# Wide products: the first attention's values and the mixing take 512 moving columns, and the final weights' broadcast waits for the last down columns

## Chip, cores and metric

One core of one Trainium2 chip runs the whole program in one launch. The metric is the device time in microseconds (us) of that core, as a median of timed runs. Before the change it is 448.3 us, median of 3 runs (447.51 to 448.79).

## What is computed

One decoder layer on 256 tokens of width 1024, all in fp32: two gated attentions side by side, a cross-attention over 256 memory tokens, and a mixture of 32 experts of which each token uses two.

```python
h = rmsnorm(x)
q_a,k_a,v_a | q_b,k_b,v_b | gate_a | gate_b = h @ w_in      # 1024 x 4352
a = moba_attention(q_a, k_a, v_a)    # 8 heads of 64, causal at 256 tokens
b = swa_attention(q_b, k_b, v_b)     # 8 query heads, 2 key heads, window 128
merged = sigmoid(g_a) * (a @ moba_out_w) + sigmoid(g_b) * (b @ swa_out_w)
x = x + merged @ mix_out_w           # "mixing", 1024 x 1024
x = x + cross_attention(rmsnorm(x), rmsnorm(mem), wq, wkv, wo)
x = x + hier_moe(rmsnorm(x), ...)    # 32 experts: silu(x wg) * (x wu) then wd
return rmsnorm(x) * final_norm_g
```

## The kernel before

**Projections.** Every weight matrix of the dense part is cut into chunks of 256 output columns, and each chunk into two halves of four blocks of 128 rows (`both_halves`, tables `halves` and `kinds`). Half g (512 KB) goes through a ring: SyncE loads it into one of three slots of `w_raw` (`load_half`, L367), ScalarE rounds it to `w_hi` (`split_hi`, L622), VectorE makes the remainder `w_lo` (`split_lo`, L871), and TensorE takes both. SP refills a raw slot when `split_lo` of the half three before is done, ScalarE rewrites a `w_hi` when TensorE is through with the half three before (`half_done`). TensorE forms each product in three matmuls of the reduced type fp32r: high by high, high by low and low by high, in the function `product` (L1292, L1293, L1294). The expert products are plain fp32.

**Orientation.** `half_chunk` decides per kind which operand stands in the array and which moves. For queries, keys and gates the weights stand and the 256 tokens move. For `va`, `vx`, `mix` and `xo` 128 tokens stand and the chunk's 256 weight columns move, with the two token tiles in the two halves of one bank `PJ[c % 2]` ("proj" in the rows). The names in a row come in no fixed order of the two operands.

```python
if kind in ("va", "vx", "mix", "xo"):
    op = product(ps[:, j * T:(j + 1) * T], xcol, W, start, stop)
```

A chunk's first half waits until the chunk two before has been read out of its bank. A half is 4 blocks x 2 tiles x 3 = 24 matmuls of 256 moving columns. The `va` chunks are c = 4 and 5, the last under no attention work. `evacuate` on ScalarE writes `va` (L631), each chunk by itself. `mix` has four chunks, between `kx` chunk 0 and `kx` chunk 1. After each of them VectorE adds the bank to the residual `xres` (`add_residual`, L1018), and TensorE transposes 256 columns of `xres` (`transpose_residual`, L1270) for the next norm: units 0 to 2 after mix chunks 1 to 3, unit 3 after the `kx` chunk. ScalarE and VectorE make `h2T_hi` and `h2T_lo` from a unit (`unit_hi` L612, `unit_lo` L862).

**Order of work.** There is no scheduler. Each engine's program is written out in its order, and semaphores join them. SyncE's queue also carries the prefetch of the first experts: `load_first(9)` and `load_first(10)` (1 MB each) stand between the loads of mix halves 2 and 3, and 4 and 5, and the first of them waits for `mg_lo`, the last part of the merged rows.

**Experts.** 24 slots of 1 MB hold expert weights. A load waits until TensorE has used the slot (`chunk_used`) or until the dense part has left the memory under it. The last group of four experts is loaded in smaller pieces (`load_last`, L416). Its last chunk comes as two transfers of 256 columns (`last_in[11]`, then `last_cols_in`), taken by `down_last_columns` (L1646).

**The end.** ScalarE issues the load of `fin_g` (L828), a broadcast of the final norm's 1024 weights to 128 partitions, 512 KB, on its own queue right behind its copy of the last `y0_sb` (L819). VectorE needs it for `fin_half` (L1254).

## Time and profile before

| | |
|---|---|
| median of 3 runs | 448.3 us (447.51 to 448.79) |
| the profiled execution's own time | 449.94 us |
| its span, first to last instruction | 448.2 us |
| TensorE matmul busy | 407.3 us, 91% of the span |
| VectorE, ScalarE, GpSimd busy | 189.2, 156.1, 39.1 us |
| DMA moved | 139.53 MB, mean 311 GB/s |

The profile is one execution. Busy time of an engine says how long it worked, and not that the end waited for it. For that there is the chain that ended last, followed back from the last instruction to what released each step. Matmuls overlap, so the time that one costs in a stream is the distance between starts, and not its own duration.

### The profile page before, as it was taken

How to read it: one execution, taken by the hardware profiler on the slowest of the kernel's cores; microseconds unless marked ns; L12 is line 12 of the kernel's file. 1: busy time of each engine (PE TensorE's matmuls, PEld its weight loads, DVE VectorE, ACT ScalarE, POOL GpSimd, SP SyncE). 2: the span in 40 equal slices, each digit the busy share in tenths (PEclk: the TensorE clock that was granted, in tenths of full speed). 3: DMA queues.
4: the chain of work that ended last, by engine and by line, in shares of the span. 5: the costliest groups of instructions: out<-in, count | busy, mean ns of one | idle time of the engine just before them, and what ended most of it. 6: DMA issues, size and time to landing. Idle time of an engine off the chain costs nothing.

```text
span 448.2 us, 8050 instructions
## 1 busy us (share of the span) xinstructions
PE 407.3 (91%) x3276; PEld 309.5 (69%) x3276; DVE 189.2 (42%) x353; ACT 156.1 (35%) x303; POOL 39.1 (9%) x80
## 2 busy tenths in 40 slices
PE   8989999999999999999999989899879838758994
PEld 7989999999999999999899635344333313313632
DVE  3574676677557965654654411121211102102113
ACT  6544554566438744465835310100000100001013
POOL 4010222422200000000400200000000000000000
PEclk9999999999999999999999999999998969959999
DMA  7879775766784678696399999999999999999993
GB/s 233 266 197 297 245 236 189 231 199 196 250 273 139 217 240 285 198 356 192 125 360 374 367 424 419 421 421 422 420 421 423 421 422 422 423 422 407 407 368 126
DMA packets 57236, 139.53 MB, mean 311 GB/s; under 512 B 5334, under 2 KB 40182, under 8 KB 47990
## 3 DMA queue, kind: packets, MB, share of 16 engines
q1 hardware_dynamic: 56848, 138.31, 83.2%
q10 hardware_dynamic: 358, 0.80, 0.5%
q8 instruction: 21, 0.34, 0.3%
q14 instruction: 9, 0.07, 0.1%
HBM read 138.06 MB, written 1.05 MB: 310 GB/s over the span
## 4 chain that ended last, share of the span: by engine, by line
PE 73%; DMA 15%; SPq 6%; ACT 2%; DVE 2%; issue 1%; DVEq 0%; POOL 0%; ACTq 0%
PE proj L1292 13%; PE proj L1293 12%; PE proj L1294 12%; DMA moe_pair<-in_expert_w_up_dram 12%; PE proj L1585 8%; SPq L377 5%; PE score L1540 4%; PE score L1608 4%; PE proj L1566 2%; DMA mem_raw<-in_mem_dram 2%; PE attno L1657 2%; PE attno L1372 1%; PE probt L1292 1%; PE probt L1294 1%; PE probt L1293 1%
## 5 line engine op out<-in xcount | busy, mean ns | idle before, releaser
L871 DVE TENSOR_TENSOR w_lo<-w_raw,w_hi 128x1024 fp32r<-128x1024 f32 x64 | 78.5, 1229 | 44.8 <-ACT w_hi L622 44.5
L622 ACT ACTIVATE w_hi<-w_raw 128x1024 fp32r<-128x1024 f32 x64 | 67.7, 1059 | 38.1 <-PE proj L1294 20.2
L1292 PE MATMUL proj<-hT_hi,w_hi 128*128 128x256 f32 x232 | 67.5, 291 | 2.5 <-DVE w_lo L871 2.1
L1585 PE MATMUL proj<-moe_pair,moe_x 128*32 128x512 f32 x384 | 50.7, 674 | 18.9 <-DMA moe_pair<-in_expert_w_up_dram 18.9
L1293 PE MATMUL proj<-hT_lo,w_hi 128*128 128x256 f32 x232 | 65.6, 283 | 0.0
L1294 PE MATMUL proj<-hT_hi,w_lo 128*128 128x256 f32 x232 | 65.6, 283 | 0.0
L1210 DVE TENSOR_TENSOR moe_x<-score,gains_moe 128x256 f32<-128x256 f32 x32 | 13.6, 425 | 93.7 <-PE score L1540 93.7
L815 ACT ACTIVATE hid<-proj 128x256 f32<-128x256 f32 x8 | 3.1, 384 | 138.7 <-PE proj L1585 115.3
L1292 PEld LDWEIGHTS proj<-hT_hi,w_hi 128*128 128x128 f32 x232 | 44.4, 191 | 6.4 <-issue 4.5
L1585 PEld LDWEIGHTS proj<-moe_pair,moe_x 128*32 128x32 f32 x384 | 13.1, 121 | 47.0 <-issue 45.9
L1293 PEld LDWEIGHTS proj<-hT_lo,w_hi 128*128 128x128 f32 x232 | 44.4, 192 | 0.0
L1294 PEld LDWEIGHTS proj<-hT_hi,w_lo 128*128 128x128 f32 x232 | 44.4, 191 | 0.0
L1540 PEld LDWEIGHTS score<-sel,xg 128*128 128x128 f32 x256 | 30.4, 192 | 10.3 <-issue 10.3
L1540 PE MATMUL score<-sel,xg 128*128 128x128 f32 x256 | 32.1, 278 | 0.7 <-DVE sel L1179 0.7
L534 POOL TENSOR_TENSOR rnorm<-mean_eps,mhalf 128x1 f32<-128x1 f32 x10 | 5.7, 584 | 303.2 <-DVE mean_eps L847 303.2
L1608 PE MATMUL score<-moe_pair,hidT 128*32 128x512 f32 x240 | 27.4, 595 | 3.3 <-ACT hidT L817 3.3
L550 POOL TENSOR_SCALAR scores<-scores,rinv 128x128 f32<-128x128 f32 (+1 forms) x32 | 21.2, 680 | 66.1 <-DVE rinv L909 66.1
L1608 PEld LDWEIGHTS score<-moe_pair,hidT 128*32 128x32 f32 x240 | 7.0, 109 | 18.6 <-issue 13.9
L648 ACT ACTIVATE scores<-scores,nmax 128x128 f32<-128x128 f32 (+1 forms) x32 | 14.2, 445 | 13.4 <-DVE sink_arg L896 7.6
L1292 PE MATMUL proj<-w_hi,mgT_hi 128*128 128x256 f32 x64 | 18.3, 286 | 0.0
L1294 PE MATMUL proj<-w_hi,mgT_lo 128*128 128x256 f32 x64 | 18.1, 283 | 0.0
L1293 PE MATMUL proj<-w_lo,mgT_hi 128*128 128x256 f32 x64 | 18.1, 283 | 0.0
(293 smaller groups left out, 770.5 us busy)
## 6 DMA issues: line engine op xcount, KB each, us to landing
moe_pair<-in_expert_w_down_dram SPq DMA_DIRECT2D x27, 1024.0 KB, 25.9
moe_pair<-in_expert_w_gate_dram SPq DMA_DIRECT2D x24, 1024.0 KB, 18.9
moe_pair<-in_expert_w_up_dram SPq DMA_DIRECT2D x24, 1024.0 KB, 20.9
w_raw<-in_w_in_dram SPq DMA_DIRECT2D x33, 512.0 KB, 4.4
moe_pair<-in_expert_w_gate_dram SPq DMA_DIRECT2D x16, 512.0 KB, 10.7
moe_pair<-in_expert_w_up_dram SPq DMA_DIRECT2D x16, 512.0 KB, 10.9
moe_pair<-in_expert_w_down_dram SPq DMA_DIRECT2D x10, 512.0 KB, 6.2
w_raw<-in_xattn_wkv_dram SPq DMA_DIRECT2D x8, 512.0 KB, 3.8
```

What stands on the lines that cost most here:

```text
L377: sp.dma_start(slots[s][:].unsqueeze(1), src).then_inc(moe_in[s], 16)
L550: pool.tensor_scalar(scores[:, j % 2, hh, cols], scores[:, j % 2, hh, cols], rinv[:, j % 2, i:i + 1], 1.0, ALU.mult, ALU.mult).then_inc(s_ ...
L622: act.activation(w_hi[g % NS][:], w_raw[:, g % NW], ACT.Copy).then_inc(hi_done, 1)
L648: act.activation(scores[:, b, hh, cols], scores[:, b, hh, cols], ACT.Exp, bias=nmax[:, b, tt, hh:hh + 1], accum_out=rsum[:, b, i:i + 1]).t ...
L871: dve.tensor_tensor(w_lo[g % NS][:], w_raw[:, g % NW], w_hi[g % NS][:].bitcast(F32), ALU.subtract)\
L1210: dve.tensor_tensor(moe_x[:, pair], SC[u % 2][:, 0:2 * P].rearrange("p (k s) -> p k s", k=2), gains_moe[:, u // 2, pair].unsqueeze(2) .bro ...
L1292: pe.matmul(ps, a[0], b[0], start=start, stop=False, skip_group_check=True)
L1293: pe.matmul(ps, a[0], b[1], start=False, stop=False, skip_group_check=True)
L1294: return pe.matmul(ps, a[1], b[0], start=False, stop=stop, skip_group_check=True)
L1540: op = pe.matmul(SC[k // 2 % 2][:, (k % 2) * P:(k % 2 + 1) * P], xg[:, t, k * P:(k + 1) * P], sel[:, t].rearrange("p e s -> p (e s)"), sta ...
L1585: op = pe.matmul(PJ[0][e * WIN:(e + 1) * WIN, :].rearrange("p (j f) -> p j f", j=2), moe_x[:, k % 4, e * WIN:(e + 1) * WIN], pair[:].rearr ...
L1608: return pe.matmul(SC[half][e * WIN:(e + 1) * WIN, :], hidT[:, kt, e * WIN:(e + 1) * WIN], weights, start=kt == 0, stop=kt == KF - 1)
```

## The change

Three edits. (1) The two `va` chunks, and each pair of `mix` chunks, are cut in another way: four quarters of two row blocks and 512 columns in place of four halves of four row blocks and 256 columns. A quarter is as large as a half (512 KB) and goes through the same ring. TensorE takes it in a new function `wide_quarter`: 2 blocks x 2 token tiles x 3 = 12 matmuls of 512 moving columns, each token tile into a whole bank of its own: `va` into the pair PO, mix columns 0 to 511 into PO, and 512 to 1023 into the pair SC ("attno" and "score" in rows). (2) What follows from it: `va` is read out once, at its end; the residual is added in two steps of two adds; transposes of units 0 and 1 stand after the sixth and eighth mix quarter, units 2 and 3 after the `kx` chunk; waits on the PJ banks skip the wide kinds (`bank_user_before`); two waits of TensorE on constants move ahead of `va`. (3) The issue of the `fin_g` load waits on ScalarE for `last_in[11]`, the first half of the last down columns.

```diff
@@ tables
+    def wide_quarters(w, col):
+        return [w[:, i * 2:(i + 1) * 2, col:col + 2 * CW] for i in range(4)]
...
-        halves += both_halves(win, c * CW)
+        if kinds[c] == "va":
+            halves += wide_quarters(win, c * CW) if kinds.count("va") == 1 else []
+        else:
+            halves += both_halves(win, c * CW)
...
+        VA_BANKS = PO
+        MIX_BANKS = (PO, SC)
@@ SyncE, load_half
-                sp.dma_start(w_raw[:, g % NW], halves[g]).then_inc(w_in_sem[g % NW], 16)
+                raw = w_raw[:, g % NW]
+                if kinds[g // 2] in WIDE:
+                    raw = raw.rearrange("p (a b) n -> p a (b n)", a=2)
+                sp.dma_start(raw, halves[g]).then_inc(w_in_sem[g % NW], 16)
@@ ScalarE
+            def evacuate_values():
+                act.wait_ge(half_done, 2 * last["va"] + 2)
+                for t in range(TT):
+                    act.wait_ge(rs_done, t + 1)
+                    act.activation(va[:, t], VA_BANKS[t][:], ACT.Copy, scale=rnorm[:, 0, t:t + 1]).then_inc(ev_act, 1)
...
             for m in range(4):
                 step(at["mix"] + m)
-                if m:
-                    unit_hi(X2_NORM, h2T_hi, m - 1)
+                if m >= 2:
+                    unit_hi(X2_NORM, h2T_hi, m - 2)
             step(last["kx"])
+            unit_hi(X2_NORM, h2T_hi, 2)
             unit_hi(X2_NORM, h2T_hi, 3)
...
             expert_quad(more * 2 + 3, GU_CHUNKS - 2)
+            act.wait_ge(last_in[MOE_CHUNKS - 1], 16)
             act.dma_start(fin_g[:], final_norm_g...).then_inc(fin_in, 16)
@@ VectorE
+            def add_mixed(banks, col):
+                for t in range(TT):
+                    dst = xres[:, t, col:col + 512]
+                    dve.tensor_tensor(dst, dst, banks[t][:], ALU.add).then_inc(ev_dve, 1)
...
-            for c in range(at["mix"], last["mix"] + 1):
+            for d in range(2):
+                c = at["mix"] + 2 * d
                 step(c)
-                dve.wait_ge(half_done, 2 * c + 2)
-                add_residual(PJ[c % 2], (c - at["mix"]) * CW)
-                if c > at["mix"]:
-                    unit_lo(X2_NORM, h2T_hi, h2T_lo, c - at["mix"] - 1)
+                if d:
+                    unit_lo(X2_NORM, h2T_hi, h2T_lo, 0)
+                step(c + 1)
+                dve.wait_ge(half_done, 2 * c + 4)
+                add_mixed(MIX_BANKS[d], d * 512)
+            unit_lo(X2_NORM, h2T_hi, h2T_lo, 1)
             step(last["kx"])
+            unit_lo(X2_NORM, h2T_hi, h2T_lo, 2)
             unit_lo(X2_NORM, h2T_hi, h2T_lo, 3)
@@ TensorE
+            def wide_quarter(g, banks, hi, lo, ready=None):
+                kind, b = kinds[g // 2], g % NS
+                i = (g - 2 * at[kind]) % 4
+                pe.wait_ge(lo_done, g + 1)
+                if ready is not None:
+                    pe.wait_ge(ready, i + 1)
+                W = [w[b][:].rearrange("p (a b) n -> p a (b n)", a=2) for w in (w_hi, w_lo)]
+                for k in range(2):
+                    X = (hi[:, 2 * i + k], lo[:, 2 * i + k])
+                    for t in range(TT):
+                        op = product(banks[t][:], [v[:, t * P:(t + 1) * P] for v in X], [w[:, k] for w in W],
+                                     i == 0 and k == 0, i == 3 and k == 1)
+                op.then_inc(half_done, 1)
...
-            for m in range(4):
-                chunk(at["mix"] + m, mgT_hi, mgT_lo, mg_lo, 0, 2)
-                if m:
-                    transpose_residual(NT_BANKS, m - 1, evac_count(at["mix"] + m - 1))
+            M = 2 * at["mix"]
+            for g in range(M, M + 4):
+                wide_quarter(g, MIX_BANKS[0], mgT_hi, mgT_lo, mg_lo)
+            for g in range(M + 4, M + 8):
+                wide_quarter(g, MIX_BANKS[1], mgT_hi, mgT_lo)
+                if g % 2:
+                    transpose_residual(NT_BANKS, (g - M - 4) // 2, evac_count(at["mix"] + 1))
             chunk(last["kx"], memT_hi, memT_lo)
+            transpose_residual(NT_BANKS, 2, evac_count(last["mix"]))
             transpose_residual(NT_BANKS, 3, evac_count(last["mix"]))
```

What TensorE does around the end of the mixing. Before, the last matmuls of mix chunk 1, the transposes of unit 0, and the first matmuls of mix chunk 2:

```order
L1292 MATMUL proj<-w_hi_72,mgT_hi 128x256
L1293 MATMUL proj<-w_lo_75,mgT_hi 128x256
L1294 MATMUL proj<-w_hi_72,mgT_lo 128x256
L1270 MATMUL probt<-ident,xres 128x128 x4
L1292 MATMUL proj<-w_hi_70,mgT_hi 128x256
L1293 MATMUL proj<-w_lo_73,mgT_hi 128x256
L1294 MATMUL proj<-w_hi_70,mgT_lo 128x256
```

Now, the end of the sixth mix quarter, the same transposes, and the start of the seventh:

```order
L1325 MATMUL score<-w_hi_71,mgT_hi 128x512
L1326 MATMUL score<-w_lo_74,mgT_hi 128x512
L1327 MATMUL score<-w_hi_71,mgT_lo 128x512
L1303 MATMUL probt<-ident,xres 128x128 x4
L1325 MATMUL score<-w_hi_72,mgT_hi 128x512
L1326 MATMUL score<-w_lo_75,mgT_hi 128x512
L1327 MATMUL score<-w_hi_72,mgT_lo 128x512
```

The matmuls are twice as wide and half as many, and the first transposes stand two quarters later than they stood in halves.

What VectorE does in the mixing (`w_lo` rows are the splits of coming halves, `xres` rows the residual adds, `h2T_lo` rows the units). Before, from the second split under mix chunk 0:

```order
L871 TENSOR_TENSOR w_lo_75<-w_raw,w_hi_72 128x1024
L1018 TENSOR_TENSOR xres<-xres,proj 128x2x256
L871 TENSOR_TENSOR w_lo_73<-w_raw,w_hi_70 128x1024
L871 TENSOR_TENSOR w_lo_74<-w_raw,w_hi_71 128x1024
L1018 TENSOR_TENSOR xres<-xres,proj 128x2x256
L862 SCALAR_TENSOR_TENSOR h2T_lo<-probt,gains,h2T_hi 128x256 x2
L871 TENSOR_TENSOR w_lo_75<-w_raw,w_hi_72 128x1024
L871 TENSOR_TENSOR w_lo_73<-w_raw,w_hi_70 128x1024
L1018 TENSOR_TENSOR xres<-xres,proj 128x2x256
```

Now, from the same split:

```order
L895 TENSOR_TENSOR w_lo_75<-w_raw,w_hi_72 128x1024
L895 TENSOR_TENSOR w_lo_73<-w_raw,w_hi_70 128x1024
L895 TENSOR_TENSOR w_lo_74<-w_raw,w_hi_71 128x1024
L1047 TENSOR_TENSOR xres<-xres,attno 128x512 x2
L895 TENSOR_TENSOR w_lo_75<-w_raw,w_hi_72 128x1024
L895 TENSOR_TENSOR w_lo_73<-w_raw,w_hi_70 128x1024
L886 SCALAR_TENSOR_TENSOR h2T_lo<-probt,gains,h2T_hi 128x256 x2
L895 TENSOR_TENSOR w_lo_74<-w_raw,w_hi_71 128x1024
L895 TENSOR_TENSOR w_lo_75<-w_raw,w_hi_72 128x1024
L1047 TENSOR_TENSOR xres<-xres,score 128x512 x2
```

The adds stand in pairs, the first pair behind two more splits than the first add stood before.

## Rows read from the trace of the kernel before

**Rows 1.** The page, part 2: GB/s in 40 equal slices of the span.
```profile
GB/s 233 266 197 297 245 236 189 231 199 196 250 273 139 217 240 285 198 356 192 125 360 374 367 424 419 421 421 422 420 421 423 421 422 422 423 422 407 407 368 126
```
**Rows 2.** Busy time by stretch: window, busy us (count) by engine, clock, DMA share, GB/s.
```profile
36.10:47.70 11.60, 11.60 (x99) 11.47 (x98) 5.60 (x5) 4.97 (x6) 0.00 (x0) 1.00 0.82 256
134.00:163.00 29.00, 29.00 (x246) 29.00 (x245) 24.47 (x34) 21.19 (x31) 0.00 (x0) 1.00 0.57 180
164.50:189.00 24.50, 24.50 (x208) 24.50 (x207) 13.55 (x16) 10.42 (x13) 0.00 (x0) 1.00 0.80 264
212.00:222.00 10.00, 10.00 (x72) 9.45 (x71) 6.23 (x15) 8.68 (x21) 2.79 (x5) 1.00 0.36 118
```
**Rows 3.** The chain that ended last, in order of time: start, us, what.
```profile
176.21 0.44 PE probt L1270 x4
212.47 1.73 PE score L1454 x8
288.66 0.86 PE proj L1657 x2
292.16 3.57 PE proj L1585 x32
369.97 26.55 DMA moe_pair<-in_expert_w_up_dram
396.75 6.49 PE proj L1585 x32
```
**Rows 4.** The timeline of TensorE at the mixing's first and last products, and in chunk 8 (128 columns).
```profile
66.35 0.22 PE L1292 MATMUL proj<-w_hi,hT_hi 128*128 128x128 f32 x1
67.37 0.22 PE L1292 MATMUL proj<-w_hi,hT_hi 128*128 128x128 f32 x1
...
164.53 0.28 PE L1292 MATMUL proj<-w_hi,mgT_hi 128*128 128x256 f32 x1
164.65 0.28 PE L1293 MATMUL proj<-w_lo,mgT_hi 128*128 128x256 f32 x1
```
**Rows 5.** Groups by shape, weight loads (PEld): mean ns of one.
```profile
L1293 PEld LDWEIGHTS proj<-w_lo,mgT_hi 128*128 128x128 f32 x64 | 12.3, 192 | 0.0
L1608 PEld LDWEIGHTS score<-moe_pair,hidT 128*32 128x32 f32 x240 | 7.0, 109 | 18.6 <-issue 13.9 <-ACT hidT L817 4.7
```
**Rows 6.** The timelines of ScalarE and VectorE: values, mix halves 3 and 5.
```profile
47.80 0.84 ACT L631 ACTIVATE va<-proj,rnorm 128x256 f32<-128x256 f32 x2 [1.75 <-PE proj L1294]
50.87 0.40 ACT L648 ACTIVATE scores<-scores,nmax 128x128 f32<-128x128 f32 x1 [1.28 <-DVE nmax L886]
169.83 1.06 ACT L622 ACTIVATE w_hi<-w_raw 128x1024 fp32r<-128x1024 f32 x1 [3.56 <-DMA w_raw<-in_mix_out_w_dram]
170.92 1.23 DVE L871 TENSOR_TENSOR w_lo<-w_raw,w_hi 128x1024 fp32r<-128x1024 f32 x1 [3.40 <-ACT w_hi L622]
172.07 0.68 DVE L1018 TENSOR_TENSOR xres<-xres,proj 128x512 f32<-128x512 f32 x1
176.39 1.23 DVE L871 TENSOR_TENSOR w_lo<-w_raw,w_hi 128x1024 fp32r<-128x1024 f32 x1 [2.51 <-ACT w_hi L622]
```
**Rows 7.** The last 13 us: timeline, and the down loads' KB and us to landing.
```profile
423.70 5.04 SPq L416 DMA_DIRECT2D moe_pair<-in_expert_w_down_dram  x2
moe_pair<-in_expert_w_down_dram SPq DMA_DIRECT2D x1, 512.0 KB, 12.8
435.04 0.37 ACTq L828 DMA_DIRECT2D fin_g<-in_final_norm_g_dram  x1
fin_g<-in_final_norm_g_dram ACTq DMA_DIRECT2D x1, 512.0 KB, 4.0
438.55 0.61 PE L1646 MATMUL score<-moe_pair,hidT 128*32 128x256 f32 x8
440.00 1.28 DVE L1254 TENSOR_TENSOR fin_half<-attno,fin_g 128x512 f32<-128x512 f32 x2
442.03 0.21 DVE L847 TENSOR_SCALAR mean_eps<-mean_sq 128x1 f32<-128x1 f32 x1 [0.75 <-ACT fin_rows L595]
```

More of the change, by code:

```diff
@@ L85, in hybrid_layer @@
         kinds.append(name)
-        halves += both_halves(w, col)
+        if name == "mix":
+            halves += wide_quarters(w, col) if kinds.count("mix") % 2 else []
+        else:
+            halves += both_halves(w, col)
     for m in range(2):
@@ L93, in hybrid_layer, with bank_user_before @@
     ON_DVE = {"qa": 1, "ka": 1, "qb": 1, "kvb": 1, "gate": 1, "merge": 1, "mix": 1, "xo": 2}
+    WIDE = ("va", "mix")
+    def bank_user_before(c):
+        return next(e for e in range(c - 2, -1, -2) if kinds[e] not in WIDE)
     def evac_count(c):
@@ L627, in evacuate @@
                 act.wait_ge(half_done, 2 * c + 2)
-                if k == "va":
-                    for t in range(TT):
-                        act.wait_ge(rs_done, t + 1)
-                        op = act.activation(va[:, t, i * CW:(i + 1) * CW], src[:, t * CW:(t + 1) * CW], ACT.Copy,
-                                            scale=rnorm[:, 0, t:t + 1])
-                elif k == "kx":
+                if k == "kx":
                     op = act.activation(kx[:, 2 * i:2 * i + 2], two, ACT.Copy)
@@ L682, in _ @@
                 split_hi(2 * c + 3)
-                if kinds[c] not in ON_DVE:
-                    evacuate(c)
+                if c == last["va"]:
+                    evacuate_values()
                 if c == 0:
@@ L1303, in half_chunk @@
                 if h == 0 and c >= 2:
-                    pe.wait_ge(ev_dve if kinds[c - 2] in ON_DVE else ev_act, evac_count(c - 2))
+                    e = bank_user_before(c)
+                    pe.wait_ge(ev_dve if kinds[e] in ON_DVE else ev_act, evac_count(e))
                 if g == 2 * at["merge"] + 1:
@@ L1363, in pair_values @@
                 else:
-                    pe.wait_ge(ev_act, evac_count(at["va"] + i // 2))
+                    pe.wait_ge(ev_act, evac_count(last["va"]))
                 pe.wait_ge(pt_sb, 2 * j + 2)
@@ L1401, in _ @@
                     half_chunk(g, hT_hi, hT_lo, nt_lo, 0, 2)
+                elif kinds[g // 2] == "va":
+                    if g == 2 * at["va"]:
+                        pe.wait_ge(c_gain, 4)
+                        pe.wait_ge(c_sink, 1)
+                    wide_quarter(g, VA_BANKS, hT_hi, hT_lo)
                 else:
@@ L1418, in _ @@
                     op.then_inc(row_ps, 1)
-            pe.wait_ge(c_gain, 4)
-            pe.wait_ge(c_sink, 1)
             for i in range(STEPS):
```

## The prediction

> **What bounds the kernel now.** I first read the busy shares: TensorE is busy 91% of the span. Then the transfers in 40 slices of 11.2 us [rows 1], which split the span in two: in the first twenty slices (to 224 us) they move 125 to 356 GB/s, and from the 24th on nearly always about 422. So the dense part is not bound by transfers on the whole, and the expert part is. Then the stretches [rows 2]. In the values' chunks (36.1 to 47.7 us) and in the mixing (164.5 to 189.0 us) TensorE is busy for the whole window, at a granted clock of 1.00 (2.4 GHz), while VectorE works about half of it and the transfers 0.80 to 0.82 of it. Both stages of the change are bound by how fast matmuls follow each other.
>
> Then the chain that ended last [rows 3]. In the dense part it is made of matmuls, one behind the other. In the expert part it runs through transfers of which the last takes 26.55 us, in a queue behind others, and is over at 369.97 + 26.55 = 396.5 us; from there matmuls lead to the end. The question is whether a gain of the dense part comes through the second half. The DMA share is 0.36 between 212 and 222 us [rows 2], so the queues have nothing to send there. The expert loads behind that gap wait for memory which TensorE's dense work gives back. If this work ends earlier, the whole stream of expert loads starts earlier by as much and, being saturated, ends earlier by as much. I count a gain of the dense part in full.
>
> **What a product costs.** In the mixing two starts lie 0.12 us apart [rows 4]. The 256 columns by themselves take 256 / 2.4 GHz = 0.107 us. Chunk 8 shows what the rest is: between its rows at 66.35 and 67.37 us it has six matmuls of 128 columns and three of 256. With 0.12 for each of the three, 1.02 - 0.36 = 0.66 is left for six, 0.11 each, where 128 columns stream in 0.053. So a spacing of 0.11 to 0.12 doesn't go down with the columns; something else sets it. The weight load fits: one of 128 columns takes 192 ns and one of 32 takes 109 [rows 5], so 96 columns cost 83 ns, or 0.86 ns each, and 128 of them 0.11 us. Each matmul has its own load. At 256 moving columns the load and the stream are equally long and the pair costs 0.12.
>
> With 512 columns the stream takes 0.213 us and the load has half of that to hide in. No row shows fp32r at 512. The nearest rows are plain fp32 products, whose every record streams its columns twice: the cross-attention's scores (256 columns, 0.213 us of streaming, a load of 128 columns each) come to 1.73 / 8 = 0.216, and those back to tokens (512 columns, 0.427 us) to 0.86 / 2 = 0.43 [rows 3]. Both are 0.003 over the streaming. The first has just the stream and the load that a wide matmul will have. I take **0.217 us**. The bounds: 0.213 (the streaming alone) below, and 0.240 above, twice the spacing of today. Between them lies 0.227, if the 0.013 that a matmul now has over its streaming is a fixed price of each fp32r matmul.
>
> The Trainium skill, TensorE: Matmul & The Clock Gate, section Back-to-back issue gap, gives a sustained spacing of about 131 ns at 512 columns in real streams. The sum would be 144 x (240 - 131) ns = 15.7 us by it, and the time 432.6. The trace speaks against it: no spacing there is below the columns divided by 2.4 GHz.
>
> **The sum, part by part.**
> - Values: 4 halves x 24 = 96 matmuls of 256 become 4 quarters x 12 = 48 of 512. 48 x (0.240 - 0.217) = **1.1 us** less, all on the path [rows 2].
> - Mixing: 8 x 24 = 192 become 96. 96 x 0.023 = **2.2 us** less. A quarter takes 12 x 0.217 = 2.60 us where a half took 2.88.
> - The four transposes of `xres` stay four at 0.44 us [rows 3], moved only. Their cover is not needed, they are in the stream in both kernels.
> - Feeding the quarters: split_hi 1.06 and split_lo 1.23 us each [rows 6], 2.3 one after the other, and two quarters (5.2 us) are there for them. The tight place is the transfers, since the first experts' loads stand between those of mix halves 2 to 5. Half 3 is rounded from 169.83 on, when its load has landed, and its split is over at 170.92 + 1.23 = 172.15; TensorE will want it at 164.53 + 3 x 2.60 = 172.33. Half 5 is split at 176.39 + 1.23 = 177.62 and wanted at 164.53 + 5 x 2.60 = 177.53. So a stall of **0.1 us** at the sixth quarter (today, with 2.88 a half, the slack is 1.0 at half 3 and, with a transpose before it, 1.8 at half 5). Against it stands that the loads now have runs of 2 KB for 1 KB: w_in's loads go at 256 / 0.82 = 312 GB/s of full share [rows 2], the experts' at 422 [rows 1], so each 512 KB may take up to 0.4 us less. I count nothing for that.
> - Residual adds: four of 0.68 us [rows 6] before and after. Now two stand together, 1.4 us, with two splits of 1.23 behind them; the seventh quarter's split is then over at 177.62 + 1.4 + 1.2 = 180.2, and wanted at 180.57, behind the transposes. Covered, with 0.3 us to spare. If it were not, the loss would be what is missing, some tenths.
> - Transposes of units 2 and 3 both follow the `kx` chunk; the norm's rows made of them are wanted a chunk (2 x 2.88 us) later, and each unit takes ScalarE two copies of 256 columns, 0.84 us [rows 6], and VectorE about as much. Nothing.
> - Values read out at once: two copies of 512 columns, about 1.2 us for 0.84, late by the first chunk's. ScalarE's next step there had 1.28 us to spare [rows 6], and the values are first used two attention steps later. Nothing. The PJ banks are now free longer, and the waits moved ahead of `va` are for constants made at the program's start. Nothing.
> - The final weights. Today the broadcast is issued at 435.04 and lands 4.0 us later, at 439.0, and VectorE takes it at 440.0 [rows 7]. The last down columns' first transfer is issued at 423.7 and lands 12.8 later, at 436.5; TensorE takes it at 438.55, 2 us later. So what the wait protects isn't waited for, and **gains nothing**. What it can cost: issue at 436.5, landing by 440.5, the two products of 1.28 us over by 441.8, and VectorE's next step comes at 442.03. Covered by 0.2 us; behind the waiting instruction on ScalarE stand only the final squares, which wait for the return to tokens that ends after it. Bounds: 0 to +1 us, I take 0.
>
> In all 1.1 + 2.2 - 0.1 = 3.2 us less. The profiled execution took 449.94 us and would take 446.7. It stands 1.6 over the median of the runs shown, so for the median: 448.3 - 3.2 = **445.1 us**, 0.7% less. About 0.3% (1.3 us) is what a measurement of this kernel can tell from no change.
>
> **Rivals.**
> - *A fixed price of each fp32r matmul*, 0.013 over the stream: spacing 0.227, gain 144 x 0.013 = 1.9 us, **446.4**. For it: 0.12 is more than chunk 8's 0.11, so the load alone doesn't explain all. Against: the plain fp32 rows have 0.003 [rows 3]. 13 in 100.
> - *The gain stays inside.* Either spacing goes with the columns (0.240), against which chunk 8 speaks, or the expert stream isn't moved, since something else than TensorE's progress sets its start. **448.2**. For it: the chain's transfers of 26.5 us [rows 3]. Against: the DMA share of 0.36 before the stream. 11 in 100.
> - *The clock falls in the wide products* (slower). Each product of three now goes to the other bank than the one before, for 31 us in all. If TensorE's writes then stop for short times often enough, the granted clock could go to 0.50 (1.2 GHz), and a wide matmul would take 512 / 1.2 = 0.427 us. It decides from 3.2 / 0.21 = 15 such matmuls on, and is over 0.3% slower from 22 of the 144. The mixing wholly at the low clock gives 445.1 + 96 x 0.21 = **465.3**. Against it: the merging between 134 and 163 us changes its bank every 2.9 us at a clock of 1.00 [rows 2], and the products that take long are those behind a wait for a transfer, 6.49 us at 396.75 where the same ones at 292.16 take 3.57 [rows 3]. 5 in 100. The Trainium skill, TensorE: Matmul & The Clock Gate, section A second HAM failure mode, tells of such a fall in a kernel that cycles through banks; by that rule, this change is a loss.
> - *The wait does nothing*: for the broadcast this is my forecast. Spacing under the streaming time, 432.6: 1 in 100.
>
> **How the numbers follow.** The forecast has 70 in 100. Its own range is 444.5 (spacing 0.213) to 446.1 (a late broadcast). The runs before spread by 0.5 to 0.8 around their median, so the low end is 443.9. The high end takes in the fixed price with its spread, 446.4 + 0.6 = 447.0. No gain, the low clock and the page's spacing are left out, 17 in 100. Faster by over 0.3%: 0.70 and most of the 0.13, less some for the spread, 0.78. Within 0.3%: 0.16. Slower: 0.06.
>
> **What would show it.** Right: in the profile after, wide matmuls start 0.216 to 0.22 us apart, the four values' quarters take 10.4 us for 11.5, the mixing 21.7 up to the `kx` chunk, with two transposes in it, for 24.5 with three, TensorE waits at most some tenths at the sixth quarter, the clock is 1.00 there, the DMA's low stretch before the expert stream is as deep and 3 us earlier, and the last long transfer ends near 393.3. Wrong: a spacing of 0.227 or more; a wait for `w_lo` of a microsecond in the mixing; an expert stream that starts earlier and ends as late; VectorE waiting for `fin_g` past 442 less the gain.

## The result, and the profile after

The changed kernel takes 446.97 us (median of 20 runs, 445.89 to 447.74) against 448.04 for the kernel before (20 runs, 447.04 to 449.37). The ratio is 0.9973, 95% interval 0.9963 to 0.9983: 1.2 us less, between 0.8 and 1.7. The forecast was 3.2 us less. The time lies in the range given, and the gain is little over a third of the forecast.

The profiled execution took 445.89 us, 4.05 less than the one of before, and this number misleads. It is the fastest of its 20, and that of before was slower than all 20. Where the 4.0 us between the two spans went is read off TensorE's timelines, by the first start of each stage:

| stretch, us | before | after | less |
|---|---|---|---|
| start of the span to the first product of the values | 36.09 | 34.57 | 1.52 |
| values, to the first scores | 11.60 | 11.00 | 0.60 |
| attention, merging, first `kx` chunk | 116.84 | 116.83 | 0.01 |
| mixing, to the second `kx` chunk | 24.24 | 22.63 | 1.61 |
| from there to the cross-attention's scores | 23.54 | 23.98 | -0.44 |
| scores to the first quad behind the last long transfer | 184.44 | 184.41 | 0.03 |
| that quad's start to the end of the span | 51.45 | 50.78 | 0.67 |

The first stretch has nothing that was changed: in the experiments below it is 34 to 35 us for changed and unchanged products alike. The 1.61 and the -0.44 go together, since one transpose of 0.44 was moved. The wide products give 0.60 + 1.61 - 0.44 = 1.77 us.

The profile after, three stretches: window, busy us (count) by engine (PE, PEld, DVE, ACT, POOL), clock, DMA share, GB/s.

```profile
35.30:45.60 10.30, 10.30 (x48) 8.26 (x46) 4.92 (x5) 3.77 (x4) 0.00 (x0) 1.00 0.92 294
162.40:185.20 22.80, 22.80 (x107) 18.89 (x106) 12.20 (x13) 9.71 (x11) 0.00 (x0) 1.00 0.81 282
209.00:219.00 10.00, 10.00 (x72) 9.41 (x71) 6.21 (x14) 8.97 (x22) 3.08 (x5) 1.00 0.36 116
```

Against [rows 2]: TensorE is busy through both wide stages, with nothing between its instructions, at a clock of 1.00. No stall came at the sixth quarter. The DMA share ahead of the expert stream is 0.36 as before, 3.3 us earlier. What differs from the forecast is how fast the matmuls follow each other. TensorE's timeline after, in the values and in the mixing, has one row for each:

```profile
35.50 0.39 PE L1326 MATMUL attno<-w_lo,hT_hi 128*128 128x512 f32 x1
35.73 0.39 PE L1327 MATMUL attno<-w_hi,hT_lo 128*128 128x512 f32 x1
35.95 0.39 PE L1325 MATMUL attno<-w_hi,hT_hi 128*128 128x512 f32 x1
36.18 0.39 PE L1326 MATMUL attno<-w_lo,hT_hi 128*128 128x512 f32 x1
36.41 0.39 PE L1327 MATMUL attno<-w_hi,hT_lo 128*128 128x512 f32 x1
...
173.31 0.39 PE L1325 MATMUL score<-w_hi,mgT_hi 128*128 128x512 f32 x1
...
176.48 0.39 PE L1327 MATMUL score<-w_hi,mgT_lo 128*128 128x512 f32 x1
```

From 35.50 to 36.41 are four steps of 0.2275 us; from there to the last product of the values, at 45.25, are 39 of 0.2267. From 173.31 to 176.48, in the mixing, are 14: 0.226. The streaming alone is 0.213, the forecast had 0.217. 144 x (0.240 - 0.2275) = 1.8 us, which is the 1.77 of the table.

The end of the chain after, in order of time: start, us, what.

```profile
366.58 26.61 DMA moe_pair<-in_expert_w_up_dram
393.42 5.66 PE proj L1641 x32
...
420.29 12.83 DMA moe_pair<-in_expert_w_down_dram
433.14 3.61 DMA fin_g<-in_final_norm_g_dram
436.77 1.29 DVE fin_half L1287 x2
```

The last long transfer ends at 366.58 + 26.61 = 393.19 where it ended at 396.52 [rows 3]. Behind it something new stands on the chain: the last down columns' first transfer, the broadcast that now waits for it, and the products that need the broadcast. In the timeline after, VectorE waits there:

```profile
433.14 0.38 ACTq L852 DMA_DIRECT2D fin_g<-in_final_norm_g_dram  x1
435.07 0.42 DVE L1266 COPY y_last<-score 128x256 f32<-128x256 f32 x1 [7.99 <-PE score L1702]
436.77 1.29 DVE L1287 TENSOR_TENSOR fin_half<-attno,fin_g 128x512 f32<-128x512 f32 x2 [0.85 <-DMA fin_g<-in_final_norm_g_dram]
437.98 0.20 DVE L871 TENSOR_SCALAR mean_eps<-mean_sq 128x1 f32<-128x1 f32 x1
```

Its two products with the final weights (`fin_half`) start 0.85 us late, when the broadcast has landed, and `mean_eps` follows them directly, where it waited 0.75 us for ScalarE before [rows 7].

So two things were off: the spacing, and the cover of the broadcast. The 1.77 us of the trace are also more than the 1.2 of the medians, so the experiments ask three questions. Does each part give what the trace says (e1 to e4)? Does a gain of the dense part come through to the end (e6, e7)? What does the late broadcast cost (e5, e9 to e12)? And e8 asks what the 0.014 us beyond the streaming are. Theory A: the wide products give what the spacing of 0.2275 allows, 1.8 us, and the late broadcast takes back 0.1 to 0.2. Theory B: the broadcast takes back about 1 us. Theory C: a part of the dense gain is lost before or in the stream of expert loads.

### The profile page after: what moved, and what is told of

It is laid out like the page before. It is cut to its first block, busy times and chain, and to the rows that moved or that the text cites. A ratio compares the mean times of both kernels' runs of the same rounds, so it can differ in the third digit from the quotient of the medians.

```text
span 444.2 us, 7753 instructions
## 1 busy us (share of the span) xinstructions
PE 404.0 (91%) x3132; PEld 300.0 (68%) x3132; DVE 189.1 (43%) x353; ACT 155.6 (35%) x301; POOL 39.1 (9%) x80
## 4 chain that ended last, share of the span: by engine, by line
PE 72%; DMA 18%; SPq 4%; ACT 2%; DVE 2%; issue 1%; DVEq 0%; POOL 0%
DMA moe_pair<-in_expert_w_up_dram 12%; PE proj L1325 11%; PE proj L1326 10%; PE proj L1327 10%; PE proj L1641 8%; PE score L1664 4%; PE score L1596 4%; SPq L397 4%; DMA moe_pair<-in_expert_w_down_dram 3%; PE proj L1622 2%; PE attno L1326 2%; PE attno L1325 2%; PE attno L1327 2%; PE attno L1421 1%; PE probt L1325 1%; PE probt L1327 1%
## 5 line engine op out<-in xcount | busy, mean ns | idle before, releaser
L1641 PEld LDWEIGHTS proj<-moe_pair,moe_x 128*32 128x32 f32 x384 | 12.2, 120 | 46.9 <-issue 45.9
L1269 DVE COPY y_sb<-score 128x512 f32<-128x512 f32 x7 | 4.8, 691 | 29.0 <-PE score L1664 29.0
L1713 PE MATMUL attno<-y_sb,selwT 128*128 128x512 f32 x32 | 15.8, 617 | 0.8 <-ACT y_sb L842 0.8
L1713 PEld LDWEIGHTS attno<-y_sb,selwT 128*128 128x128 f32 x32 | 5.4, 189 | 11.4 <-ACT y_sb L842 5.9
```

What stands on the lines that cost most here:

```text
L1641: op = pe.matmul(PJ[0][e * WIN:(e + 1) * WIN, :].rearrange("p (j f) -> p j f", j=2), moe_x[:, k % 4, e * WIN:(e + 1) * WIN], pair[:].rearr ...
L1713: pe.matmul(ACC[t][half][:], selwT[:, t * P:(t + 1) * P], (y0_sb, y1_sb)[half][:], start=False, stop=True, skip_group_check=True).then_inc ...
```

## Experiments

They fall into three groups, each on a chip of its own and each timed against the kernel before on that chip: medians of before 448.15 us (35 runs) for e1 to e4, 448.56 (17) for e5 to e7, 447.86 (31) for e9 to e12.

### The parts one by one: e1 to e4

e1 takes only the wait out of the changed kernel.

```diff
             expert_quad(more * 2 + 3, GU_CHUNKS - 2)
-            act.wait_ge(last_in[MOE_CHUNKS - 1], 16)
             act.dma_start(fin_g[:], final_norm_g...).then_inc(fin_in, 16)
```

> The changed kernel without the wait before the final weights' broadcast. Theory A (each fp32r matmul costs 0.014 us over its streaming, so the wide stages give 1.8 us, and the late broadcast costs 0.1 to 0.2 at the end): 1.8 us less than before, 0.1 to 0.2 faster than the change as a whole; the broadcast lands about 1 us before VectorE takes it. Theory B (the wide stages give about 2 us or more and the late broadcast eats near 1 us in most runs): 2 to 2.5 us less than before. Theory C (the gain is partly lost before or in the expert stream): no faster than the change, about 1.1 us less than before.

Measured: 446.94 us, ratio 0.9963 (0.9946 to 0.9981).

e2 puts only the wait into the kernel before, the same line on the other side.

> The kernel before with the wait before the broadcast alone. Theory A: 0.1 to 0.2 us slower than before, the first final product starts 0.3 to 0.9 us later against the last copy of y and the mean 0.1 later. Theory B: 0.5 to 1 us slower. Theory C: no difference.

Measured: 447.70 us, ratio 0.9991 (0.9972 to 1.001).

e3 has the wide values alone, without the wait, e4 the wide mixing alone, without the wait.

```diff
@@ e3
-    WIDE = ("va", "mix")
+    WIDE = ("va",)
@@ e4
-    WIDE = ("va", "mix")
+    WIDE = ("mix",)
```

(with the halves, copies, adds and transposes of the other kind as in the kernel before)

> Only the values' chunks are wide, mixing as before, no wait before the broadcast. Theory A: 48 x 0.0125 = 0.6 us less. With a spacing of 0.217, which the prediction took, it would be 1.1 less. Theory C: less than 0.4 less, since in the profile the values' stage is 0.6 shorter and part of it is lost later.

Measured: 447.93 us, ratio 0.9997 (0.9981 to 1.0014).

> Only the mixing is wide, values as before, no wait before the broadcast. Theory A: 96 x 0.0125 = 1.2 us less; with the values' 0.6 it adds up to the 1.8 of the kernel without the wait. Theory C: under 0.8 less, or the two parts add up to less than 1.4.

Measured: 447.25 us, ratio 0.9977 (0.996 to 0.9995).

In the timelines the parts are additive to the hundredth: the values take 11.00 us in e1 and e3 and 11.61 in e2 and e4; mixing to scores takes 46.61 in e1 and e4, 47.79 in e2 and 47.78 in e3. The times agree with this as far as they can tell: 1.7 us less for both parts (0.85 to 2.4), 0.1 for the values, 1.0 for the mixing. A wait that by itself took 1 us or more is excluded by the upper end of e2 (1.001, 0.45 us) for the kernel before.

### Does a gain come through: e6 and e7

e6 leaves one of the three products out of the mixing.

```diff
-            def product(ps, a, b, start, stop):
+            def product(ps, a, b, start, stop, two=False):
                 pe.matmul(ps, a[0], b[0], start=start, stop=False, skip_group_check=True)
-                pe.matmul(ps, a[0], b[1], start=False, stop=False, skip_group_check=True)
+                if not two:
+                    pe.matmul(ps, a[0], b[1], start=False, stop=False, skip_group_check=True)
...
-                            op = product(ps[:, j * T:(j + 1) * T], xcol, W, start, stop)
+                            op = product(ps[:, j * T:(j + 1) * T], xcol, W, start, stop, two=kind == "mix")
```

> The kernel before without the product of high by low parts in the mixing: 64 matmuls of 256 columns less, 64 x 0.12 = 7.7 us less TensorE work in the mixing. It leaves out that product of the mixing. It tests whether a gain of the dense part comes through the expert stream. Theory A (it comes through in full): what the mixing gets shorter in the trace, up to 7.7 us, less what it then waits for its weights' transfers and splits (VectorE needs 1.23 a half, ScalarE 1.06, a half would take 1.92 for 2.88, a transfer of 512 KB 1.25 to 1.7), is seen whole in the last long transfer's end and in the time: x_scores' first matmul to the last quad behind the stream stays 184.4 us within 0.3, where the clock in the routing stays 1.00. Theory C (a part is lost before the stream): the distance from x_scores to the last quad grows by half or more of what the mixing got shorter.

Measured: 445.14 us (4 runs), ratio 0.9941 (0.9917 to 0.9964). Mixing to scores takes 43.96 us for 47.78, 3.8 less and not 7.7. Most of the rest turned into a wait that the waits of TensorE from 162 to 208 us list:

```profile
PE proj L1292 <- DVE w_lo L871: 2.9, 2, 2.1
```

VectorE in turn waits there for ScalarE, and ScalarE 3.9 us for a transfer, the one behind the first experts' loads. From the scores to the quad behind the stream it is 184.40 us, as before. In the trace, what the mixing gained reached the quad whole; the medians show 2.7 to 3.4 us, and 3.8 would be a ratio of 0.9915, just beyond the end of the interval.

e7 adds work ahead of the cross-attention's scores.

```diff
+            warm_wide(PT[0], 8)
             x_scores(0)
```

> The kernel before with eight plain fp32 products of 512 columns more on TensorE ahead of the cross-attention's scores, 8 x 0.86 = 6.9 us, whose results nobody reads. Theory A: the stream's start and the time move by 6.9 us, to 455.0, ratio 1.0153. Theory C: the time moves by clearly less than 6.9 us, since other work or transfers set the start of the expert stream; by 3.5 or less if half of a gain is lost.

Measured: 455.07 us, ratio 1.015 (1.0128 to 1.0172), 6.7 us more. The chain shows the added products in front of the scores:

```profile
211.06 6.87 PE probt L1386 x16
217.92 1.73 PE score L1454 x8
```

and from the scores to the quad 184.61 us. The stream of expert loads shifts with TensorE's dense work by the full amount: e7 shows it for work that is added, in the trace and in the time, and e6 for work that is taken away, in the trace. Theory C falls, and that step of the prediction stands.

### What sets the spacing: e8

A program of its own; two of its streams, the first and the one of L106:

```python
            for i in range(n):
                pe.matmul(banks[0][:, 0:512], stat[:, i % 8], move[:, i % 4], **flags(i, n))
...
            for i in range(n):
                pe.matmul(banks[0][0:32, 0:512], stat[:, i % 8, 0:32], move[:, i % 4], **flags(i, n))
```

`stat` and `move` are fp32r, `stat_b` and `move_b` bf16, `rows` plain fp32. L100 changes its bank every three matmuls, L102 has the same stationary operand throughout, L104 opens and closes every matmul by itself, L106, L114 and L118 have 32 stationary columns. L112 is L110 with the same stationary operand. The first stream (L98) is left out, since its first matmul still took 0.579 us.

> Streams of matmuls by themselves; nothing of the layer is computed, the output is a copy of x. 64 fp32r matmuls in each stream, no waits, all with the clock up. Theory A1 (a fixed price of 0.014 us for each fp32r matmul, whatever the width): spacings of 0.2275 at 512 columns, 0.174 at 384, 0.121 at 256; with 32 stationary columns or the same stationary operand each time no different. Theory A2 (the price belongs to the weight load of fp32r): 0.213 to 0.217 at 512 with 32 stationary columns or with the same stationary operand, 0.227 with 128 different ones. Theory A3 (it belongs to the change of bank every three matmuls): 0.213 to 0.217 in the stream into one bank, 0.227 in the stream that changes. At 128 columns by the load's reading 0.11 with 128 stationary columns and well less with 32. bf16 at 512 columns: 0.213 to 0.217. Plain fp32: 0.43 to 0.44 at 512, 0.216 to 0.23 at 256.

The instructions by line in e8's trace: duration in ns (min/median/max), first and last start.

```profile
L100 PE MATMUL bank<-move,stat x64: 389/389/389, 32.7 to 47.0; 128*128 128x512 f32 x64
L102 PE MATMUL bank<-move,stat x64: 389/389/389, 47.2 to 61.5; 128*128 128x512 f32 x64
L104 PE MATMUL bank<-move,stat x64: 388/389/389, 61.7 to 76.0; 128*128 128x512 f32 x64
L106 PE MATMUL bank<-move,stat x64: 391/394/397, 76.2 to 90.8; 128*32 128x512 f32 x64
L108 PE MATMUL bank<-move,stat x64: 334/334/342, 91.0 to 102.0; 128*128 128x384 f32 x64
L110 PE MATMUL bank<-move,stat x64: 278/283/283, 102.1 to 109.7; 128*128 128x256 f32 x64
L112 PE MATMUL bank<-move,stat x64: 281/283/283, 109.8 to 117.3; 128*128 128x256 f32 x64
L114 PE MATMUL bank<-move,stat x64: 280/280/281, 117.5 to 124.9; 128*32 128x256 f32 x64
L116 PE MATMUL bank<-move,stat x64: 222/274/280, 125.0 to 132.0; 128*128 128x128 f32 x64
L118 PE MATMUL bank<-move,stat x64: 223/223/223, 132.1 to 135.9; 128*32 128x128 f32 x64
L123 PE MATMUL bank<-move_b,stat_b x64: 272/272/273, 154.9 to 161.8; 128*128 128x256 bf16 x64
L121 PE MATMUL bank<-move_b,stat_b x63: 379/379/379, 141.1 to 154.7; 128*128 128x512 bf16 x63
L126 PE MATMUL bank<-rows x48: 592/592/595, 161.9 to 182.1; 128*128 128x512 f32 x48
```

The distance of the first and last start over the number of steps between them is the spacing (63 steps; 47 in L126 and L128, where each product has two records). The starts in the table are those of TensorE's timeline, which has them to 0.01 us:

| stream | first, last start | spacing, us | streaming | beyond it |
|---|---|---|---|---|
| fp32r, 512 columns (L100; L102 and L104 the same) | 32.67, 46.95 | 0.2267 | 0.2133 | 0.013 |
| fp32r, 384 (L108) | 91.02, 101.95 | 0.1735 | 0.1600 | 0.013 |
| fp32r, 256 (L110; L112 the same) | 102.12, 109.67 | 0.1198 | 0.1067 | 0.013 |
| fp32r, 128 (L116) | 125.01, 131.99 | 0.1108 | 0.0533 | 0.057 |
| 32 stationary columns, 512 (L106) | 76.19, 90.78 | 0.2316 | 0.2133 | 0.018 |
| 32 stationary columns, 256 (L114) | 117.47, 124.89 | 0.1178 | 0.1067 | 0.011 |
| 32 stationary columns, 128 (L118) | 132.10, 135.88 | 0.0600 | 0.0533 | 0.007 |
| bf16, 512 (L121) | 141.14, 154.73 | 0.2157 | 0.2133 | 0.002 |
| bf16, 256 (L123) | 154.95, 161.83 | 0.1092 | 0.1067 | 0.003 |
| plain fp32, 512 (L126), a record | 161.94, 182.11 | 0.4291 | 0.4267 | 0.002 |
| plain fp32, 256 (L128), a record | 182.54, 192.68 | 0.2157 | 0.2133 | 0.002 |

With 128 stationary columns the price of 0.013 us is the same at 512, 384 and 256 moving columns: it is paid once for each matmul, so twice the width saves one of two. It is not the bank's, and not that of opening a sum. It is not the load's in the main: a load of 32 columns takes 0.002 off at 256 and lengthens the spacing by 0.005 at 512. bf16 and plain fp32 pay 0.002 to 0.003. So the price belongs to fp32r; why the reduced type has it stays open. Theory A1 stands for 128 stationary columns and widths from 256 on. Its other half, that 32 stationary columns make no difference, does not: there the excess is 0.018, 0.011 and 0.007 at 512, 256 and 128 columns, so it goes with the width and is no fixed price, and this stays open too. At 128 moving columns the load does rule: the spacing is 0.111 with 128 stationary columns and 0.060 with 32. So the reading of chunk 8 in the prediction was right for 128 columns, and was carried to 256, where the load is nearly hidden and streaming and the price of the type make up the 0.120.

### The end: e5 and e9 to e12

e5 and e12 let the broadcast wait for the very last down columns. e9 issues it behind the last squares. e10 is the changed kernel again, e11 is e1 again.

```diff
@@ e5, e12
-            act.wait_ge(last_in[MOE_CHUNKS - 1], 16)
+            act.wait_ge(last_cols_in, 16)
             act.dma_start(fin_g[:], final_norm_g...).then_inc(fin_in, 16)
@@ e9
-            act.wait_ge(last_in[MOE_CHUNKS - 1], 16)
-            act.dma_start(fin_g[:], final_norm_g...).then_inc(fin_in, 16)
             for half in range(2):
                 for t in range(TT):
                     act.wait_ge(back_ps[t][half], more * 2 + 4)
                     squares(FINAL_NORM, ACC[t][half][:], t, half, fin_rows)
+            act.dma_start(fin_g[:], final_norm_g...).then_inc(fin_in, 16)
```

> The changed kernel, with its broadcast of the final weights waiting for the very last down columns (a transfer of 256 KB more) instead of the ones before. It doubles the suspected cost. Theory A (the dense part gains 1.8 us and the broadcast as changed is only just late, by 0.1 to 0.2 us): the broadcast is issued about 1.3 us later than in the changed kernel and is already on the path there, so all of this lengthens the end: from y_last's first product to mean_eps about 3.7 us for 2.43, and the time is 1.2 to 1.4 us over the changed kernel's 446.97, near 448.2, ratio to before 1.000. Theory B (the broadcast's wait eats about 1 us already, and is what hid the rest of the gain): the end of the changed kernel would have 1 us of waiting in it, and this one 2.3 us; the time comes out the same as by A, but the distance from y_last to mean_eps would be 4.6. If the broadcast had slack left in the changed kernel: less than 1 us more.

> The changed kernel with the broadcast of the final weights issued by ScalarE behind the last squares, without the wait. In the changed kernel's profile it would then be issued near 438.4 instead of 433.1 us, land near 442.1 and hold up the end in full. It tells whether the end of timed executions is the one of the profile. If it is: 5.2 us over the changed kernel, near 452.2, ratio to before near 1.009. If the broadcast lands sooner in timed executions than in profiled ones, as the run that waited for the very last columns suggests (its profile had 2.0 us more in its tail, its median only 0.5): 3.5 us or less over the changed kernel.

> The changed kernel again, on the same chip as the three beside it. Theory A (the dense part gives 1.8 us, the late broadcast takes back 0.1 to 0.7 with how long the first quad behind the stream takes, 0.2 in the mean): 1.6 us less than before, ratio 0.9964. Theory B (the broadcast takes back most): ratio 0.998 or more, and 1 us or more over the kernel without the wait.

> The changed kernel without the wait of the broadcast, again. Theory A: 1.8 us less than before, ratio 0.996, and 0.2 us under the changed kernel beside it. Theory B: the same 1.8 us, but 1 us or more under the changed kernel.

> The changed kernel whose broadcast waits for the very last down columns, again. In its first profile the end was bound by the broadcast, 52.9 us behind the last quad's start, whatever that quad takes, for 50.7 in the changed kernel: by this 2.2 us over the changed kernel beside it (1.5 to 2.2). If timed executions differ from profiled ones, or if its low median was chance of the chip: the first gives 0.5 again, the second 1.5 to 2.2.

| broadcast | median | ratio to before |
|---|---|---|
| not waiting, wide (e11) | 446.81 | 0.9973 (0.9956 to 0.999) |
| as changed (e10) | 446.92 | 0.9975 (0.9957 to 0.9994) |
| waits for the last columns (e5; e12) | 447.47; 447.92 | 0.9977 (0.9963 to 0.9991); 0.9993 (0.9976 to 1.0011) |
| behind the squares (e9) | 451.07 | 1.0072 (1.0048 to 1.0097) |

What the profiles show is in the quad that stands behind the last long transfer. It is the same work in every kernel, and takes 5.05 to 6.58 us. From its start to the end of the span:

| | quad, us | to the end, us |
|---|---|---|
| no wait: e4, e11 | 5.05, 5.08 | 50.27, 50.31 |
| no wait: e7, e6 | 5.63, 5.79 | 50.63, 50.79 |
| no wait: e3, before, e1 | 6.25, 6.49, 6.58 | 51.19, 51.45, 51.55 |
| wait as changed: e10, e2 | 5.16, 5.20 | 50.92, 50.67 |
| wait as changed: after | 5.66 | 50.78 |
| for the last columns: e5, e12 | 5.07, 5.10 | 52.94, 51.92 |
| behind the squares: e9 | 5.38 | 54.98 |

Without a wait the end goes with the quad, down to a floor of 50.3. With the wait as changed the floor is 50.7 to 50.9. The two ends of e11 and of e10, in the chain:

```profile
393.39 5.08 PE proj L1640 x32
...
422.82 11.81 DMA moe_pair<-in_expert_w_down_dram
436.85 0.70 ACT fin_rows L615 x2
```

```profile
394.58 5.16 PE proj L1641 x32
...
421.52 12.95 DMA moe_pair<-in_expert_w_down_dram
434.49 3.63 DMA fin_g<-in_final_norm_g_dram
438.15 1.29 DVE fin_half L1287 x2
```

In both TensorE is early enough to wait for the very last down columns (0.28 us in e11, 0.20 in e10). In e10 VectorE then waits another 1.16 us for the broadcast. The timeline of e10 has the row of this wait:

```profile
438.15 1.29 DVE L1287 TENSOR_TENSOR fin_half<-attno,fin_g 128x512 f32<-128x512 f32 x2 [1.16 <-DMA fin_g<-in_final_norm_g_dram]
```

The timeline of e11 has the wait of TensorE, and one of VectorE behind it:

```profile
434.68 0.64 PE L1701 MATMUL probt<-moe_pair,hidT 128*32 128x256 f32 x8 [0.28 <-DMA moe_pair<-in_expert_w_down_dram]
435.38 0.42 DVE L1265 COPY y_last<-probt 128x256 f32<-128x256 f32 x1 [0.49 <-PE probt L1701]
```

So the wait costs 0.4 to 0.65 us when the quad takes 5.1 to 5.2, and 0.15 at 5.66 (50.78 for 50.63). At 6.5 it should cost nothing, since the end is at 51.4 there without it; no execution with the wait had so long a quad. Seven of the thirteen profiled executions of the layer had 5.4 or less, which makes some 0.3 us in the mean, an estimate. The medians agree with that without proving it: the changed kernel's ratio is above that of the kernel without the wait by 0.0010 in the first pairing (the result and e1) and 0.0002 in the second (e10 and e11), 0.4 and 0.1 us, each uncertain by about 1.

e9 compares the end of profiled and of timed executions. Its profile has 4.1 to 4.2 us more in its end than those of the changed kernel, and its ratio is 0.0097 over that of e10, 4.3 us: they agree. It is less than the 5.2 expected, which had the broadcast issued behind the end of the squares, near 438.4. It was issued at 436.81, while ScalarE still had squares to do:

```profile
436.81 0.37 ACTq L856 DMA_DIRECT2D fin_g<-in_final_norm_g_dram  x1
436.96 0.59 ACT L615 ACTIVATE fin_rows<-probt 128x512 f32<-128x512 f32 x1
```

Waiting for the last columns costs 1.0 us in the profile of e12 against that of e10, beside it on the same chip, and 0.8 by their ratios, where 1.5 to 2.2 were expected. The profile of e5 has 2.2 us more than that of the changed kernel, and its ratio only 0.0004 more than the result's, 0.2 us, uncertain by 0.8; that this is less than in the profile, and less than the 1.2 to 1.4 expected, stays open. Theory B, 1 us for the wait of the change, falls: the traces show 0.65 at most, and e2's interval ends at 0.45 for the kernel before.

## Why the prediction was wrong

Point by point, in its own order:

- **What bounds the stages**: TensorE's rate of matmuls, in both. Right; clock 1.00, no gap.
- **The gain of the dense part counts in full**: right. e7's 6.9 us came through as 6.7, and from the scores to the quad it is 184.4 us in before, after, e3 and e6. The last long transfer ended at 393.19; forecast near 393.3, but 1.5 us of that are the early start of this execution.
- **The spacing of a wide matmul, taken as 0.217**: this is the step that failed. It was 0.227. The term of the values was 1.1 and measured 0.60, that of the mixing 2.2 and measured 1.17. The argument took the 0.003 over the streaming from plain fp32 products, the nearest in width, although the instructions in question were fp32r, for which the trace held a number as well: 0.013 over the streaming at 256 columns. That was read as the load's, on the strength of chunk 8 at 128 columns. The rival of a fixed price had the spacing exactly (0.227) and nearly the gain (1.9 us), and was given 13 in 100. The sign that the prediction named for being wrong, a spacing of 0.227 or more, is what came.
- **The stall of 0.1 at the sixth quarter**: didn't come. Its split was over at 173.87 + 1.23 = 175.10, and its first product started at 176.03. Of these 0.9 us the longer spacing gave 0.6, and 0.4 came from splits that ended earlier than in the kernel before; transfers in the mixing ran at 282 GB/s for 264 [rows 2]. At the spacing of the forecast there would have been 0.3 to spare. Adds and splits were covered.
- **The final weights' wait gains nothing and costs nothing**: a small miss of 0.3 us, inside the bounds given (0 to 1). The protection was read from an execution in which the quad took 6.49 us [rows 3], among the longest, so that TensorE came 2 us after its columns. With 5.16 (e10) it comes 0.57 us after them, at 435.04 for 434.47, and the broadcast, which is tied to the transfer and not to TensorE, is 1.2 us late.
- **The sum**: 3.2 forecast; 1.77 - 0.3 = 1.5 by the parts as measured; 1.2 (0.8 to 1.7) and 1.1 (0.3 to 2.0) by the two pairs of medians. The difference of 0.3 us is within these intervals. That the time lies in the range of 443.9 to 447.0 is in part luck: the upper end took in the rival's price, not the forecast's, and 446.97 is 0.03 under it with a kernel before that ran at 448.04 in the same comparison, for the 448.3 reckoned with.
- **The clock doesn't fall in the wide products**: right, it is 1.00 in both stages, and e8's stream with a change of bank every three matmuls has the spacing of the streams without. The Trainium skill, TensorE: Matmul & The Clock Gate, section A second HAM failure mode, has the fall for a kernel that cycles through banks at 512 columns; no run here shows it.
- **Spacing below the streaming**: not seen in e8 and in the wide products. The prediction's sentence that no spacing in the trace is below the streaming goes too far: the expert products of L1585 have 512 columns and come 3.57 / 32 = 0.11 us apart in the mean [rows 3]. They have 32 stationary columns each, and four in a row write to four different sets of 32 partitions. It holds for products with 128 stationary columns, which are those of the change. The Trainium skill, TensorE: Matmul & The Clock Gate, section Back-to-back issue gap, gives 131 ns at 512 columns sustained; every stream of e8 at 512 columns has 0.2157 us or more, and the measurement decides. The Trainium skill's formula in that section for the isolated gap, the columns over 2.4 GHz and 2.5 ns, agrees with bf16 in e8 (0.2157 and 0.1092), and is 0.011 short for fp32r.

No version here is shown to beat the changed kernel. The wide products without the wait (e1, e11) have the lower ratio in both pairings, by less than the pairs can tell.

## What to carry to other kernels

Fewer and wider instructions save the fixed price of each, and nothing else: measure that price in the kernel's own type, as the spacing less columns over clock, at the widest form the trace has. Look for what else could set the spacing at the narrower form before using it, since a load that rules at 128 columns is nearly hidden at 256. And before a late transfer is called covered, ask how the slack moves with the stretch that varies most between executions; one profile shows it at one point only.

## What was not expected of the hardware

- fp32r matmuls with 128 stationary columns cost 0.013 us each over their streaming from 256 to 512 columns, bf16 and plain fp32 0.002 to 0.003 (e8). With 32 stationary columns the spacing is longer at 512 moving ones, 0.232 for 0.227, and a little shorter at 256, 0.118 for 0.120.
- The quad behind the last long transfer varies from 5.05 to 6.58 us for the same work. In front of it TensorE waits for the transfer, 7.82 us in the profile after and 6.55 to 8.08 in the others, and in all of them the clock is at its lower level of 1.2 GHz when the work begins. Stretches of the profile after, across its start (393.42), columns as above:

```profile
389.00:393.40 4.40, 0.00 (x0) 0.00 (x0) 0.00 (x0) 0.00 (x0) 0.00 (x0) 0.69 1.01 421
393.40:396.50 3.10, 3.08 (x16) 0.80 (x20) 0.00 (x0) 0.00 (x0) 0.00 (x0) 0.50 1.02 423
```

  How soon it comes back differs: about 396.5 us in e11, where the quad began at 393.39 and took 5.08, and not before 400 in e1, where it began at 394.35 and took 6.58. e11 first:

```profile
393.30:396.50 3.20, 3.10 (x16) 0.82 (x20) 0.00 (x0) 0.00 (x0) 0.00 (x0) 0.52 1.02 422
396.50:399.00 2.50, 2.50 (x25) 0.96 (x18) 0.00 (x0) 0.00 (x0) 0.00 (x0) 1.00 1.01 419
```

```profile
397.50:400.00 2.50, 2.50 (x16) 0.61 (x12) 0.00 (x0) 0.00 (x0) 0.00 (x0) 0.50 1.02 426
```

- In three of the thirteen (e2, e4, e10) the clock fell once more, in the routing ahead of the expert stream, though TensorE had the same work there as in the others and was busy without a gap before it fell (in e10 from 236 to 240 us at 1.00; from 240 to 242 the clock is 0.67). The same stretch of e10 and of after:

```profile
242.00:248.00 6.00, 5.28 (x16) 2.54 (x15) 4.20 (x30) 5.12 (x10) 0.00 (x0) 0.83 0.86 330
```

```profile
242.00:248.00 6.00, 5.20 (x26) 3.20 (x25) 4.87 (x31) 5.27 (x10) 0.52 (x2) 1.00 0.92 350
```

  From the scores to the quad these three took 185.7, 186.5 and 185.7 us, for 184.3 to 184.7 in eight of the others. The two left, e1 and e12, took 185.3 and 185.5 at a clock of 1.00 there, which isn't explained. The fall comes in kernels with and without wide products. Together with the start and the quad this is a spread of 1 to 2 us between executions, as large as the gain, and the reason why the parts were read from the timelines and only their sum from the medians.
